# A decoder layer step on one core: the stages laid side by side

**Profile.** The page is one execution under the profiler, slowest core; times in us unless marked ns, Lnnn a source line. Parts: engine busy times, 40 slices in busy tenths (PEclk is TensorE's granted clock), DMA queues, the critical chain, the costliest instruction groups (busy, mean ns, idle before and its releaser), DMA issues.

```text
span 1045.5 us, 10030 instructions
## 1 busy us (share of the span) xinstructions
PE 847.3 (81%) x3810; PEld 371.9 (36%) x3810; DVE 542.3 (52%) x726; ACT 202.7 (19%) x385; POOL 292.1 (28%) x261
## 2 busy tenths in 40 slices
PE   7689999999457899998987989765888888778810
PEld 1144443444222334443232333223444444444300
DVE  1379999999999999642042020542111111111258
ACT  1321112100342322242000000121211222111111
POOL 4417632562101213102233232301222222221013
PEclk9689999999666575566999798876999999999955
DMA  9928778886779996616986999968999999999242
GB/s 332 399 90 290 285 281 340 275 304 207 261 276 335 371 382 249 222 41 256 361 341 267 359 333 358 373 254 294 389 410 413 412 411 412 412 412 413 107 176 82
DMA packets 79514, 318.40 MB, mean 305 GB/s; under 512 B 11090, under 2 KB 11110, under 8 KB 58473
## 3 DMA queue, kind: packets, MB, share of 16 engines
q1 hardware_dynamic: 52592, 163.56, 40.7%
q0 software_dynamic: 24576, 150.03, 38.3%
q10 hardware_dynamic: 2308, 4.31, 1.1%
HBM read 307.17 MB, written 14.85 MB: 308 GB/s over the span
## 4 chain that ended last, share of the span: by engine, by line
PE 65%; DMA 13%; DVE 11%; issue 6%; ACT 4%; SPq 1%; POOL 0%; ACTq 0%; POOLq 0%; DVEq 0%
PE bank L406 15%; PE bank L740 9%; PE bank L609 5%; PE bank L764 5%; DMA R_kv<-in_cache_v_dram,kv_index 5%; DMA R_w<-in_w_expert_up_dram 5%; PE bank L560 5%; PE bank L305 3%; PE bank L480 3%; PE bank L477 3%; PE bank L498 2%; DVE R_x L1232 2%; ACT R_h L861 2%; DMA R_w<-in_w_ada_dram 2%; DVE R_cm L1238 2%
## 5 line engine op out<-in xcount | busy, mean ns | idle before, releaser
L1732 POOL DMA_INDIRECT R_kv<-in_cache_k_dram,kv_index x64 | 98.6, 1540 | 244.6 <-DVE R_cm L1238 221.3
L1232 DVE TENSOR_TENSOR R_x<-R_kv,R_x 128x1024 f32<-128x1024 f32 x128 | 161.5, 1302 | 3.8 <-DMA R_x<-q_rows_scratch 3.8
L1238 DVE TENSOR_REDUCE R_cm<-R_x 128x16 f32<-128x1024 f32 x128 | 149.5, 1208 | 0.0
L406 PE MATMUL bank<-R_h,R_w 128*128 128x512 f32 x320 | 140.2, 599 | 1.2 <-ACT R_h L861 1.2
L1732 POOL DMA_INDIRECT R_kv<-in_cache_v_dram,kv_index x64 | 63.1, 986 | 166.3 <-PE bank L560 146.4
L560 PE MATMUL bank<-R_kv,R_cm 128*8 128x512 f32 x512 | 75.9, 676 | 19.8 <-DMA R_kv<-in_cache_v_dram,kv_index 19.6
L1808 POOL DMA_INDIRECT expert_rows_scratch<-R_h,R_part x32 | 32.0, 1001 | 211.6 <-DVE R_h L1593 204.2
L406 PEld LDWEIGHTS bank<-R_h,R_w 128*128 128x128 f32 x320 | 61.0, 192 | 79.9 <-issue 78.3
L1590 DVE COPY R_h<-bank 128x128 f32<-128x128 f32 x32 | 9.3, 292 | 147.0 <-PE bank L756 147.0
L305 PE MATMUL bank<-R_w,R_q 128*32 128x512 f32 x256 | 51.8, 938 | 13.8 <-DMA R_w<-in_w_ada_dram 8.2
L1593 DVE TENSOR_SCALAR R_h<-bank,R_part 128x512 f32<-128x512 f32 x32 | 24.0, 751 | 70.6 <-PE bank L764 70.6
(11 more groups left out here) (329 smaller groups left out, 1345.0 us busy)
## 6 DMA issues: line engine op xcount, KB each, us to landing
R_w<-in_w_ada_dram SPq DMA_DIRECT2D x24, 1024.0 KB, 8.1
R_w<-in_w_in_dram SPq DMA_DIRECT2D x12, 1024.0 KB, 7.7
R_w<-in_w_ada_final_dram SPq DMA_DIRECT2D x8, 1024.0 KB, 10.2
R_kv<-in_w_expert_gate_dram SPq DMA_DIRECT2D x8, 1024.0 KB
R_kv<-in_w_expert_up_dram SPq DMA_DIRECT2D x8, 1024.0 KB
R_kv<-in_w_expert_down_dram SPq DMA_DIRECT2D x8, 1024.0 KB
R_q<-in_w_expert_gate_dram SPq DMA_DIRECT2D x8, 1024.0 KB
R_q<-in_w_expert_up_dram SPq DMA_DIRECT2D x8, 1024.0 KB
```

The source lines that it names most:

```text
L406: last = nc.tensor.matmul(bank[m][:, :], l, r, start=(k == 0), stop=(k == KD - 1))
L1232: V.tensor_tensor(prod[:, r, :], kv_ring[:, n % RING, r, :], spread(q, [P, CH // 2, HW]), ALU.mult)\
L1238: V.reduce_sum(scores[:, b, lo:lo + CH // 2, :], prod[:, r, :].rearrange("p r (h d) -> p r h d", h=H), AX.X).then_inc(S["k_used"], 1)
L1732: pool.indirect_dma_start(kv_flat[:, g % RING, :], None, k_rows if g < NKV else v_rows, bass.IndirectOffsetOnAxis(kv_index[:, n:n + 1], 0))\
```

**Old kernel.**

- median of 3 runs: 1041.88 us (1040.42 to 1051.37)
- profiled execution, span: 1045.5 us, 3.6 above the median; the page gives no other time for it
- instructions: 10030
- PE busy: 847.3 us, 81%
- DVE busy: 542.3 us, 52%
- ACT busy: 202.7 us, 19%
- POOL busy: 292.1 us, 28%
- transfers: 318.40 MB, mean 305 GB/s
- mean granted TensorE clock: 0.844
- chain that ended last: PE 65%, DMA 13%, DVE 11%, issue 6%, ACT 4%

**Reference program.**

```python
sh1, sc1, ga1, sh2, sc2, ga2 = adaln(c, w_ada, b_ada, 6)       # silu(c) @ w (1024 x 6144) + b
h = rms_norm(x, g_norm1) * (1 + sc1) + sh1
q, k, v, f, u, gate_b, gate_c = split(h @ w_in)                 # 6 sections of 512 columns, and 8 for f
logf = log_sigmoid(f + b_forget)
attn = fox(q, k, v, cumsum(logf))                               # 8 heads x 64; scores + cum_q - cum_k, softmax, @ v
conv_y = sum(conv_w[j] * shifted(gate_c * u, j) for j in range(3))
mix = concat(rms_norm(attn, per head), rms_norm(gate_b * conv_y, per group of 64))
x = x + ga1 * (mix @ w_out)
h = rms_norm(x, g_norm2) * (1 + sc2) + sh2
# router: the best of 4 groups, in it the best 2 of 8 experts, with weights ew
x = x + ga2 * sum(ew[e] * (silu(h @ w_eg[e]) * (h @ w_eu[e])) @ w_ed[e] for e in range(32))
y = rms_norm(x, g_final) * (1 + scf) + shf                      # modulation by w_ada_final (1024 x 2048)
```

**Patch.** Nearly every stage is rewritten; the diff has some 3,100 lines. What it does:

1. **Head ("turned rows").** The first 2048 columns of w_ada are loaded as eight blocks of 128 rows x 2048 columns, in pieces of 8 KB, into eight separate places, and TensorE runs one block (4 matmuls, one per strip) each. x is turned by matmuls with a diagonal matrix of the reciprocal norms, and shift and scale are applied to the turned tile, where they are one value per partition (ScalarE for half of the blocks, VectorE for the others). The bias comes in with `vec_rows`. The query of sample 0 is spread by TensorE instead of passing through DRAM.
2. **Stages interleaved.** The other two parts of w_ada (16 blocks) run between the blocks of the sections q, k, v, in `ADA_AFTER`; the sections u, gate_c, gate_b run inside the 32 attention steps (`CONV_IN_STEP`), as do eight blocks of w_ada_final and the spreads of the modulation.
3. **Keys and values in one order.** Both kinds of chunk share a ring of five places in a fixed mixed order. 21 key chunks and 5 value chunks come before the attention steps, 32 and 37 in them, 11 and 22 after. The samples' softmax is taken for one sample at a time ("samples' gates ahead of keys" is the order within a step on VectorE: `gate_in`, `gate_out` and the conv norm stand ahead of `k_chunks(1)`).
4. **Key chunks.** One product of 2048 columns, in place in the ring, and one sum. The decay's sums are VectorE's.
5. **Paired scores.** The two heads of 128 channels are scored together; their operands lie in partitions 0 to 63 and 64 to 127.
6. **One convolution norm.** The sums over groups of 64 of all four channel blocks go into one bank, with one square root and one reciprocal, and are spread back by four matmuls.
7. **Routing.** The choice is made once for all five tiles. The last modulation is spread before the tables.
8. **Five expert places, gate in experts.** A fifth place for weights; TensorE's order is changed; the expert's result is multiplied by ga2 in the expert stage (two VectorE passes instead of one). Gathers skip the rows of empty slots.
9. **End.** The gate's product is gone, the shift is VectorE's, and the samples are laid out over 64 partitions x 128.

The core of the diff (the tests of semaphores between the lines are left out where a line says "..."):

```diff
-RING = 4
+RING = 5
...
+        first_ada = [view(R_kv, i * 2048, [4, SECS]) for i in range(4)] + [view(R_cm, i * 2048, [4, SECS]) for i in range(3)] \
+            + [view(R_w, 4096, [4, SECS])]
...
+        def value_at(m):
+            if m < V_PROMPT:
+                return 14.5 + 1.1 * m
+            if m < V_PROMPT + len(in_step):
+                return 21.5 + in_step[m - V_PROMPT]
+            if m < NKV - NCH:
+                n = m - V_PROMPT - len(in_step)
+                return 53.0 + 0.8 * n if n < 6 else 58.0 + 0.75 * (n - 6)
+            return 64.0 + 0.5 * (m - NKV + NCH)
+        order = sorted([(float(n), 0, n) for n in range(NKV)] + [(value_at(m) + 0.3, 1, m) for m in range(NKV)])
...
             def k_chunk(n):
-                for i in range(2):
-                    ...
-                    V.tensor_tensor(prod[:, r, :], kv_ring[:, n % RING, r, :], spread(q, [P, CH // 2, HW]), ALU.mult)\
-                        .then_inc(S["k_products"], 1)
+                V.tensor_tensor(keys[:, :, :], keys[:, :, :], spread(q, [P, CH, HW]), ALU.mult).then_inc(S["k_products"], 1)
+                dve.wait_ge(S["k_products"], n + 1)
+                V.reduce_sum(scores[:, b, s * CH:(s + 1) * CH, :], keys.rearrange("p r (h d) -> p r h d", h=H), AX.X)\
+                    .then_inc(S["k_used"], 1)
...
+            score_pair(0)
             for w in range(NT * H):
                 turn(w)
+                if w % 2 and w + 1 < NT * H:
+                    score_pair((w + 1) // 2)
+                if w in CONV_IN_STEP:
+                    ...
+                if w in LAST_ADA_AT:
+                    late_ada(w - LAST_ADA_AT[0])
...
+                values(step_values(w))
+                weigh(w)
...
             def cache_chunk(g):
+                kind, n = kv_seq[g]
+                if ring_prev[g] is not None:
+                    before, i = kv_seq[ring_prev[g]]
+                    pool.wait_ge(S["k_used" if before == "k" else "v_used"], i + 1)
...
+            turn_in(0)
+            for e in range(NE):
+                front_of(e)
+                if e:
+                    turn_back(e - 1)
+                if e + 1 < NE:
+                    turn_in(e + 1)
+                if e:
+                    back_of(e - 1)
...
+            def gated(s, xs, e):
+                return V.scalar_tensor_tensor(y_e[s][:, :], bank[4 + xs][:, :], tabs[:, bass.ds(e, 1)], ga2h[:, :],
+                                              ALU.mult, ALU.mult)
...
+            for e in range(WSLOTS, NE):
+                sp.wait_ge(S["gu_done"], e - 4)
+                gate_up(e, e % WSLOTS)
+                sp.wait_ge(S["y_done"], e - 4)
+                down(e, e % WSLOTS)
```

More of the change, by code:

```diff
@@ L1298, in _, with taps @@
[L1298 removed]
+            def taps(m):
+                if m == 0:
+                    dve.wait_ge(S["krow_out"], 64)
+                dve.wait_ge(S["acc_dve"], m + 1)
                 out = mix_c[:, m, 0:T]
```

2274 lines of the change are left out of this document (1288 added, 986 removed).

**Estimate beforehand.** Engines unused in turn bound the stages before the experts, transfers the experts; last value at 538, plus 293 for routing and experts, plus 34.5 for the end, gives 865.5, median 862 us, range 815 to 930.

**Outcome.** The kernel now needs 13.2% less time.

Six runs of the changed kernel give a median of 906.5 us (904.9 to 910.8), six of the kernel before 1045.8 (1040.4 to 1051.4): a ratio of 0.868, 95% interval [0.865, 0.872]. The profiled execution has a span of 903.1 us; its sum is read against that. The forecast was 862 in a range of 815 to 930: faster, in the range, and 44 us too optimistic. It lies just outside the 825 to 905 that stood for the forecast itself, in the part of the range that was left open for the rival of the ring (b), whose mechanism did not come; so the time alone is no support for the account.

What follows compares the result with a forecast made beforehand.

Steps and rivals of the forecast that it cites:

- the rival of the ring (b): Keys and values: five shared places cycle at 22 us, last value 607, time 931; chance 0.24 together with the clock rival.
- The head: Start of the kernel up to the first section product: sections begin at 44 us, 20 earlier; bounds 39 to 52.
- B: Stage of sections q, k, v: transfers 139 us, TensorE 127, VectorE 121; takes 140, ends at 184.
- C: 32 attention steps with the convolution's sections: transfers 237, TensorE 217, VectorE 216, plus 4%; takes 247, ends at 431.
- The floor: Rival: everything ahead of the last value streams at 412 GB/s, last value at 481, time 805; chance 0.13.
- The clock: Rival: the 0.64 clock stays in C, TensorE up to 340 us, time 954; chance 0.24 together with the ring's.
- The signs: Expected observations by stage: first section product, transfer rate, VectorE share and clock in C, first expert transpose, expert pitch, end.
- D: Remaining keys and values with output tiles: takes 107 us, last value chunk used at 538 against 682.6 before.
- The experts' term: Last value chunk to last scatter, routing included: transfers bound, 293 us against 316.5 before.
- Restart: Between last value and experts: five experts loaded in the gap, the sixth's load starts 62 us after the last value.
- Stream: Remaining experts' loads after the restart: 93 MB at 412 GB/s, 226 us.
- Tail: After the experts' stream: 5 us for the last expert.

Runs made afterwards that it cites:

- reordered kernel: Changed kernel with another order behind the last value chunk (earlier gather of the last sample's columns, samples' products ahead of tile 2's router product): 901.8 us, ratio 0.866.
- the old order: Changed kernel with TensorE turning each expert's rows directly ahead of its gate and up products, as before the change: 911.3 us, ratio 0.872.

**Why the prediction was right, and where it was off.**

**The head, B, C** held: sections from 46.6 (forecast 44), B 138.5 (140), C 246 to 248 (247). Of C's three needs, though, the runs single out TensorE: 24 of 30 us added to it came out, while 8 added to VectorE did not show, VectorE is busy 202 of 246, and the transfers are full only from 340 us on. I had three equals, the transfers' the longest, and 4% for collisions; TensorE needed 233 us for my 217, so that C's time came out to 1 us is in part luck.

**The interleaving** was the mechanism, and the run with late values shows it: half of the gain hangs on the place of 42 chunks. The head (17 us) and the end (12) are read from the windows and were not undone. **The ring** (rival b) is there, but gives way: cycle 19.5 measured for 19.3 needed. **The floor** (a) did not come: no stage before the experts is above 372 GB/s, though 340 to 440 us holds 403. **The clock** (d) rose to 0.87 in C; it is still 0.67 from 340 to 440. **The signs** that I had named came in part: the first section product (46.6 for 44), the experts' pitch (8.6 for 8.3) and the end did; transfers over 370 GB/s (360 in B, 337 in D), VectorE over 85% in C (82%), a clock over 0.9 there (0.87) and a first turn at 50 to 60 us (63.5) did not.

**D** took 115 for 107 us. From the last `weigh` product to the last value chunk it takes 109 to 114 us in nine profiled kernels that are the same there (112 in the changed one), so part of the miss is scatter, and I did not test what sets the rest; it is open.

**The experts' term was the mis-sized one:** 293 us from the last value chunk to the last scatter, against 322.5 (868.85 less 546.3). It is even above the 316.5 of the kernel before, where I had forecast 23 less. Its three parts:

*Restart*: 62 forecast, 72 measured. I took the first expert's products at the full clock and the routing at 55; the routing is 63.5, with TensorE's small products at half the clock (the tables 4.82 us, the first gate products 6.2). So 8.5 of the 10 us are the routing's. Its tables take 2.3 us more than at the full clock; what makes the rest is not separated, and the +18 was for the most part an estimate without rows. (The kernel lets the sixth expert's load go behind the first expert's products, not the second's, as I had it; one pitch behind 55 is the first's.)

*Stream*: 226 for 235 to the landing at 853.1. I had full rate from the first load on; the pitch of 6.6 lets the second and third loads go one by one, so 410 GB/s are reached only at 632 (272 from 618 to 632), and the last loads land at a falling rate (272 from 840 to 853). At 410 either end would be 4 to 5 us shorter, which is the 9.

*Tail*: 5 us forecast for 15.7, of which 3.4 are the last expert's gate and up products. Its hidden product stood on VectorE behind the output of the one before, which waits for its down product. With it moved the rest is 9.5 us for 12.3 to 12.7, but 10.8 in the reordered kernel, where this stretch only differs in that the last down product ran at the full clock: so the move gave 1.3 and the clock the other 1.5 to 2.

Together 10 + 9 + 11 = 30 us, with D's 8 the whole miss of 38 against the profiled span. The rest of it is the median, which lies 3.4 above that span, where I had taken 3.6 below.

That the fifth place is worth its 3.15 MB of stream held (7.0 us for 7.7). That TensorE's pitch doesn't bound the experts held for the changed kernel; in the old order it does.

**The lock.** I had priced stage C for the case that each issue waits for a whole product (419 us for all, hidden). The issues that meet a product do wait for all of it, but few do: 173 us for all 128. **The end** held to 0.2 us: 34.3 for 34.5, the first adds undisturbed:

```profile
876.65 1.23 DVE L2028 TENSOR_TENSOR R_x<-R_x,R_w 128x1024 f32<-128x1024 f32 x1 [8.58 <-DMA R_w<-expert_rows_scratch]
877.91 1.23 DVE L2029 TENSOR_TENSOR R_x<-R_x,R_w 128x1024 f32<-128x1024 f32 x1
```

**What to carry to other kernels.**

Two streams that load different engines are worth interleaving by a written order; take the gain from the stage table, and price the stage by the engine that is never idle at the clock it really gets. Where a prefetch fills its places and then stops, the time of the whole rest is the restart plus the stream: shorten what stands ahead of the first release, us for us, and don't count on the full rate at either end of the stream. Two limits that lie within a few per cent of each other (here a stretch of 244 us by TensorE's pitch and of 239 by the stream) change places with a small edit: look at what the engine waits for in each run, and not only at the time. And a mean duration can be a mix of two kinds, one held and one not.

**What the runs showed of the hardware.**

A product moved ahead can cost more than it brings by way of the clock: 12 passes that took 5.42 us behind 2 us of small products took 8.27 behind 3.4 us of them. Idle products do lift the clock (tables 2.53 us for 4.82), but each takes its own time, 0.86 us at the full clock. VectorE's smallest adds wait for a whole GpSimd instruction (2.20 us for 0.28); the Trainium skill, SBUF — State Buffer (two separate sides), says that a VectorE instruction with two SBUF inputs and a GpSimd one that reads SBUF lock each other out, and the trace agrees. GpSimd's issues of the gathers, which read their index from SBUF, are held in the same way: 0.94 us alone or beside a sum, up to 3.08 when they meet a product of 2.28, and they end 0.81 us behind it. A mean of 1.15 or 1.55 hides that.
